# Four-quadrant products in the recurrence levels, and a new order of VectorE's work around them

## What was changed

The first level (b = 2) keeps its products. In the other four, the products of both heads are issued together, once both heads of the earlier level are free, and the second head's products for the even and the odd chunks go to the other half of the partitions than before. VectorE masks the second head in two operations of 64 partitions each, which bring the halves back. On VectorE the next pair's value shift goes from before the masks of level 8 to behind its additions, the unit key from inside level 8 to behind level 16, the rest of the bonus from level 8 to level 16; decayed_a, scaled_b and decayed_b go from levels 16 and 32 to behind the levels, after decayed_key and before the transition's addition.

```diff
--- before.py
+++ after.py
@@ -83,6 +83,7 @@
 STEPS = NQ * QT
 MTILES = S // P
 MUNITS = 2 * MTILES
+CROSSED = (4, 8, 16, 32)
 MU_AMID, MU_BEHIND = {0: 0, 1: 2, 2: 3, 4: 5}, {0: 1, 3: 4}
 MU_SOLVE = len(MU_AMID) + len(MU_BEHIND)
 MU_CHAIN = MU_SOLVE + 1
@@ -1302,6 +1303,18 @@
                         if c == G - 1:
                             full_inc(ins, name)
 
+            def times_inverse_both(p, b):
+
+                names = [f"y{b}_{p}_{h}" for h in range(HEADS)]
+                outs = [take(name, G * C).rearrange("p (c t) -> p c t", c=G) for name in names]
+                for c in range(G):
+                    for q in range(PARITIES):
+                        for h in range(HEADS):
+                            ins = pe.matmul(outs[h][rows(q ^ h), c, :], NT[rows(1 - q), h, c, :],
+                                            XN[rows(1 - q), h, c, :], start=True, stop=True)
+                            if c == G - 1:
+                                full_inc(ins, names[h])
+
             def times_inverse(name, h):
 
                 out = take(name, G * C).rearrange("p (c t) -> p c t", c=G)
@@ -1436,7 +1449,10 @@
                             pe.wait_ge(x_first, p + 1)
                         else:
                             pe.wait_ge(*is_free(f"x{prev}_{p}_{h}"))
-                        times_inverse(f"y{b}_{p}_{h}", h)
+                        if b not in CROSSED:
+                            times_inverse(f"y{b}_{p}_{h}", h)
+                    if b in CROSSED:
+                        times_inverse_both(p, b)
 
                     if p == NP - 1:
                         if b == LEVELS[0]:
@@ -2598,13 +2614,16 @@
                     mean_rest(p - 1)
                 late = p + 1 if p and p + 1 < NP else None
                 for b in LEVELS:
-                    if p + 1 < NP and b == LEVELS[2]:
-                        pair_input(p + 1, "v")
                     for h in range(HEADS):
                         name = f"y{b}_{p}_{h}"
                         vec.wait_ge(*is_full(name))
-                        free_inc(vec.tensor_tensor(Y[:, h], bank(name, G * C).rearrange("p (c t) -> p c t", c=G),
-                                                   mask(f"m{b}", G), ALU.mult), name)
+                        y, m = bank(name, G * C).rearrange("p (c t) -> p c t", c=G), mask(f"m{b}", G)
+                        if h == 0 or b not in CROSSED:
+                            ins = vec.tensor_tensor(Y[:, h], y, m, ALU.mult)
+                        else:
+                            for half in range(2):
+                                ins = vec.tensor_tensor(Y[rows(half), h], y[rows(1 - half)], m[rows(1 - half)], ALU.mult)
+                        free_inc(ins, name)
 
                     if p == NP - 1 and b == LEVELS[0]:
                         gn_centre(p - 1)
@@ -2618,13 +2637,8 @@
                     if late and b == LEVELS[1]:
                         changed_key(late)
                     if p + 1 < NP:
-                        if b == LEVELS[2]:
-                            unit_key(p + 1)
+                        if b == LEVELS[3]:
                             bonus_rest(p + 1)
-                        if b == LEVELS[3]:
-                            decayed_a(p + 1)
-                        if b == LEVELS[4]:
-                            decayed_b(p + 1)
                     for h in range(HEADS):
 
                         if b != LEVELS[-1]:
@@ -2642,6 +2656,8 @@
                     if late and b == LEVELS[1]:
                         decayed_r(late)
                         weights_after(late, "r")
+                    if p + 1 < NP and b == LEVELS[2]:
+                        pair_input(p + 1, "v")
                     if norm_late(p - 1):
                         if b == LEVELS[0]:
                             gn_centre(p - 1)
@@ -2656,7 +2672,7 @@
                         memory_unit(MU_BEHIND.get(LEVELS.index(b)))
 
                     if p + 1 < NP and b == LEVELS[3]:
-                        scaled_b(p + 1)
+                        unit_key(p + 1)
                         bonus(p + 1)
                 def by_pair(x):
                     return x.rearrange("p (c q) t -> p q c t", q=PARITIES)
@@ -2668,6 +2684,9 @@
                         gate(p - 1)
                     if late:
                         decayed_key(late)
+                    decayed_a(p + 1)
+                    scaled_b(p + 1)
+                    decayed_b(p + 1)
                 else:
                     for m in range(PAIR_MIX):
                         weights_low(SPLIT_AT[f"mix{m}"])
```

## The program it belongs to

```python
def delta_rule_scan(r, w, k, v, a, b):
    def step(S, inp):
        r_t, w_t, k_t, v_t, a_t, b_t = inp
        sa = jnp.einsum('bhvk,bhk->bhv', S, a_t)
        S = (S * w_t[:, :, None, :] + sa[..., None] * b_t[:, :, None, :]
             + v_t[..., None] * k_t[:, :, None, :])
        return S, jnp.einsum('bhvk,bhk->bhv', S, r_t)
    ...
    _, y = lax.scan(step, S0, xs)
```

## The kernel as it stood

| what | value |
|---|---|
| time, median of 3 runs | 1070.66 us (1070.43 to 1071.26) |
| the profiled execution's own time | 1070.18 us |
| span of its profile | 1068.4 us |
| TensorE (PE) matmul busy | 1039.6 us, 97% |
| VectorE (DVE) busy | 653.9 us, 61% |
| ScalarE (ACT) busy | 453.0 us, 42% |
| the chain that ended last | PE 76%, DVE 16%, ACT 4%, issue 2% |
| PE busy from 430 to 475 us, of 45.00 | 44.77 us |
| DVE busy from 430 to 475 us, of 45.00 | 34.27 us |

### Its profile

One profiled execution on the slowest core, in us unless ns is written; L12 is line 12 of the kernel. 1 busy time (PEld: TensorE's weight loads), 2 busy tenths in 40 slices (PEclk: granted clock), 3 DMA queues, 4 the chain that ended last, 5 costly groups with the idle time before them and its releaser, 6 DMA issues.

```text
span 1068.4 us, 22579 instructions
## 1 busy us (share of the span) xinstructions
PE 1039.6 (97%) x9816; PEld 823.4 (77%) x9816; DVE 653.9 (61%) x1025; ACT 453.0 (42%) x732; POOL 5.6 (1%) x10
## 2 busy tenths in 40 slices
PE   7999999999999989999999999999999999999998
PEld 5777777676777777777777767787888888888887
DVE  4569999977466665868677667664443223444322
ACT  5455555686335533443535245344432112443111
POOL 0000000000000000000000000000000000000000
PEclk9999999999999999999999999999999999999999
DMA  9912224000532110110110121322222232223230
GB/s 360 377 61 99 79 81 176 1 2 2 197 118 79 60 42 22 43 42 25 39 42 22 42 81 43 124 93 99 99 99 99 99 99 88 93 96 114 89 104 30
DMA packets 26161, 95.01 MB, mean 89 GB/s; under 512 B 2896, under 2 KB 3152, under 8 KB 25552
## 3 DMA queue, kind: packets, MB, share of 16 engines
q1 hardware_dynamic: 26064, 93.57, 25.1%
HBM read 89.36 MB, written 4.19 MB: 88 GB/s over the span
## 4 chain that ended last, share of the span: by engine, by line
PE 76%; DVE 16%; ACT 4%; issue 2%; DMA 1%; SPq 1%; POOL 0%; ACTq 0%; DVEq 0%
PE psum L857 19%; PE psum L858 18%; PE psum L859 18%; DVE work L2067 5%; PE psum L867 3%; PE psum L1310 2%; PE psum L1323 2%; DVE small_temps L2218 1%; PE psum L1045 1%; PE psum L1024 1%; PE psum L1359 1%; PE psum L1382 1%; DMA work<-weights 1%; DVE in_weights_low L2123 1%; PE psum L1110 1%
## 5 line engine op out<-in xcount | busy, mean ns | idle before, releaser
L2123 DVE TENSOR_TENSOR weights_low<-ring,weights_high 128x1024 fp32r<-128x1024 f32 x70 | 85.8, 1226 | 75.3 <-ACT weights_high L1673 75.3
L1673 ACT ACTIVATE weights_high<-ring 128x1024 fp32r<-128x1024 f32 x70 | 73.6, 1052 | 127.5 <-PE psum L859 127.5
L857 PE MATMUL psum<-normed_high,weights_high 128*128 128x512 f32 x256 | 100.2, 391 | 0.2 <-DVE weights_low L2123 0.2
L859 PE MATMUL psum<-normed_high,weights_low 128*128 128x512 f32 x256 | 99.7, 389 | 0.0
L859 PE MATMUL psum<-hidden_high,weights_low 128*128 128x512 f32 x256 | 99.7, 389 | 0.0
L858 PE MATMUL psum<-normed_low,weights_high 128*128 128x512 f32 x256 | 99.6, 389 | 0.0
L858 PE MATMUL psum<-hidden_low,weights_high 128*128 128x512 f32 x256 | 99.6, 389 | 0.0
L857 PE MATMUL psum<-hidden_high,weights_high 128*128 128x512 f32 x256 | 99.6, 389 | 0.0
L2067 DVE SCALAR_TENSOR_TENSOR work<-work,small_sb 128x512 f32<-128x512 f32 x116 | 80.2, 745 | 0.2
L1643 ACT ACTIVATE work<-psum 128x384 f32<-128x384 f32 (+1 forms) x110 | 54.1, 541 | 56.3 <-PE psum L1359 18.8
L857 PE MATMUL psum<-pair_normed_high,pair_weights_high 128*128 128x512 f32 x176 | 75.8, 431 | 0.8 <-DVE normed_low L2127 0.8
(11 more groups left out here) (320 smaller groups left out, 2102.6 us busy)
## 6 DMA issues: line engine op xcount, KB each, us to landing
ring<-weights SPq DMA_DIRECT2D x135, 512.0 KB, 3.7
work<-weights SPq DMA_DIRECT2D x10, 512.0 KB, 12.9
residual<-xT SPq DMA_DIRECT2D x4, 512.0 KB, 7.1
mixed<-weights SPq DMA_DIRECT2D x4, 512.0 KB, 7.8
residual_saved<-residual SPq DMA_DIRECT2D x8, 256.0 KB, 4.4
residual<-residual_saved SPq DMA_DIRECT2D x1, 2048.0 KB, 9.0
outT<-residual SPq DMA_DIRECT2D x8, 256.0 KB, 3.3
tables_sb<-tables SPq DMA_DIRECT2D x1, 1280.0 KB, 10.4
```

Source lines behind the costliest of these rows:

```text
L857: pe.matmul(out, wh, high(k), start=first and n == 0, stop=False)
L859: ins = pe.matmul(out, wl, high(k), start=False, stop=last and n == len(order) - 1)
L1673: act.activation(wsplit(q)[0], room_of(b), ACT.Copy).then_inc(w_high, 1)
L2123: vec.tensor_tensor(low, room_of(b), high.bitcast(F32), ALU.subtract).then_inc(w_low, 1)
```

## On the chip

The edit hardly moved the run time (+0.46%).

The changed kernel takes 1073.59 us (median of 7 runs, 1073.35 to 1075.76) against 1070.4 us (7 runs, 1068.71 to 1071.26); the ratio is 1.0046 with a 95% interval of 1.0037 to 1.0056. The two medians alone give 1.0030, so the change is slower by 0.3 to 0.5 per cent.

What follows compares the result with a forecast made beforehand. TensorE was taken to bound the kernel in the levels. Of 12 us gross, 0.2 us saved in each of pairs 1 to 4, 1.2 in pair 0 and 1.0 in pair 5, about 3 us, gave 1067.7 us (1063.5 to 1072.0).

Steps and rivals of the forecast that it cites:

- The price of the four-quadrant products: In the levels: a level's 32 passes for both heads take an estimated 0.6 us in four quadrants, against 1.15 in two.
- what it gives back: Each crossed level returns about 0.5 us of TensorE; 4 levels in 6 pairs, 12 us gross, of which little should last.
- the net price of the bank wait: Pairs 1 to 4, masked-values product: waiting for the next pair's value shift to free its bank spends the gain, 0.3 us lost.
- the 0.9 us gained is spent and 0.3 lost: Pairs 1 to 4: TensorE arrives near 495.8, but additions (0.9) and shift (0.75) free the bank only near 497.0.
- The halved masking: In each crossed level: VectorE gains one half-masking, 0.4 us, and the second head waits for it.
- Levels 16 and 32 gain 0.5 again, less the later half maskings: Behind the bank wait, these levels gain 0.5 us less later half maskings; 0.2 us saved in each of pairs 1 to 4.
- Pairs 0 and 5: First and last pairs: 1.2 us saved in pair 0, whose banks do not meet, and 1.0 in pair 5.
- The three products behind the solve: Before the transition's addition: 2.06 us of VectorE put where it idles 1.98 us, fitting to about 0.1 us.
- the slower way that the prediction named: VectorE's tail passes its idle time; transition additions and state chain 0.7 us late in five pairs, 1074 us; slower: chance 0.16.

## Review

### Why the prediction was wrong

The prediction was 1067.7 us, with 1063.5 to 1072.0 as its range; the kernel took 1073.6 against 1070.4 before. The sum came out on the wrong side. Below, a time "behind the mark" is counted from the pair's addition of the identity on VectorE, which comes once in every pair, just before its levels. That makes pairs comparable.

**The cause of the loss.** The masked-values product of pairs 1 to 4 goes to the PSUM bank that holds the next pair's values, and the change lets VectorE free that bank only behind level 8's additions. TensorE then idles 1.34 us four times, 5.4 us in all. With that product in another bank and nothing else altered the kernel took 1069.2 us, and the ratio to the kernel before fell from 1.0046 to 0.9994 (0.9983 to 1.0004). VectorE's new order alone, with products and masks as before, took 1074.5 us and has the same four waits. This is shown. That the repaired kernel is not faster has a second cause, also shown: masking the second head in two halves. With one operation in its place, which leaves the values in the crossed halves, and the other bank, it took 1065.4 us, a ratio of 0.9949. With the four-quadrant products and VectorE's old order it was 1074.5 us with the halves and 1067.0 with one operation. What the halved masking costs while the bank wait is still there was not run.

**The price of the four-quadrant products: right; what it gives back: only in part.** The forecast was 0.6 us for 32 passes in place of 1.15, some 12 us gross. Most of the 24 took 0.69 us, 0.46 less, 11 us in all. The Trainium skill says in "TensorEngine Tiling (Array Packing)", section Key Properties, that different tiles of the array load weights and multiply in parallel; the 1.15 and 0.69 us of the same 32 passes agree. Little of it reaches the sum of TensorE's work: between the first and the sixth mark its busy time, for the same 4,784 records, fell from 235.95 to 231.53 us, 4.4 us, where 20 levels should give 9.2. The four-quadrant products also need both heads of the earlier level. In pair 0 they start 4.45 us behind the mark at level 4 where they started at 3.96, and that alone takes back the 0.46 us. The forecast had no term for this.

**The step that failed: the net price of the bank wait.** The forecast named this very wait, with TensorE held until the additions and the shift were done, and took its length nearly right (1.2 us forecast, 1.34 measured). The step that failed is "the 0.9 us gained is spent and 0.3 lost": in pairs 1, 3 and 4 the masked-values product started 15.75 us behind the mark before the change and 16.55 to 16.63 after it, so 0.8 to 0.9 us is lost. The forecast summed the additions' 0.9 us and the shift's 0.75 without a wait before them. Its rows, less the 1.39 us by which the pair that they came from ran late, free the bank 16.03 us behind the mark. Measured in pair 1, the additions waited 0.41 us for TensorE's update of level 8, the shift ended at 16.45, and the product started at 16.59. TensorE itself would have been there at about 15.0 to 15.25, no more than 0.5 to 0.7 us earlier than before, where the forecast had 0.9 (15.04 with the other bank; 15.25 is the end of its work before the 1.34 us).

That pair is pair 2, and it looks unlike the others. Timeline of TensorE before the change, at the mark of that pair (479.58 us):

```profile
479.53 1.10 PE L1300 MATMUL psum<-work 64*64 64x128 f32 x32 [1.17 <-issue]
```

TensorE stood for 1.17 us there with nothing that the profile names, and everything behind it in pair 2 came 1.4 us late. But VectorE's shift came late by as much (14.94 us behind the mark, 13.55 in pair 1), and from the shift's start to the masked-values product it is 2.20 us in both pairs. So the choice of pair is not what went wrong. It only hides the loss in the marks: pair 2 seems to lose nothing, as the changed kernel does not have that idle time. From mark to mark the four pairs lost 3.45 us in sum, where 0.8 saved was forecast.

**The halved masking: mis-sized.** The forecast put it at 0.4 us per level. It costs 0.67 where nothing else separates the operations. One half takes as long as the whole (421 ns at 64x256, 422 at 128x256), and it also gives up the overlap between VectorE operations: full-width masks start 0.33 us apart, the halves one behind the other's end, at 0.43 to 0.46. The Trainium skill has this in "VectorE: DVE Perf Modes", section Two Vector instructions with no wait between them: an operation whose input or output starts in another group of 32 partitions than the one before it on that memory is held until all earlier ones have finished. The starts of this trace agree: in pair 1, level 8, the first head's mask ends at 445.33 us and the first half starts at 445.37. "Levels 16 and 32 gain 0.5 again, less the later half maskings" turned into its contrary. Between the masked-values product and the last update pair 1 lost another 0.32 us (the last update starts 23.65 against 22.49 us behind the mark) and pair 2 0.03. The 0.41 us that pair 3 gained and the 0.25 that pair 4 lost are no more than one idle time of TensorE without a named releaser, in pair 3 before the change and in pair 4 after it.

**Pairs 0 and 5: wrong too, for want of the gain and by the halved masking.** They were to save 1.2 and 1.0 us. Pair 0 lost 0.17 us, mark to mark, and pair 5 lost 0.6 up to its last transitions. In pair 5, where the value shift, the decays and the other moved operations do not occur, the last update started 26.03 us behind the mark before and 26.32 after; with one masking it started at 25.16, so the products would have saved 0.9 and the halves cost 1.2. In pair 0 the new order with products and masks as before took 45.59 us from mark to mark, 0.95 less than before the change, and the four-quadrant products with the halved masks brought that to 46.71; even with one masking and the other bank it was 46.07. There the four-quadrant products gave nothing at all.

**What stays open.** With the other bank and one masking the kernel is about 5 us faster than before, half of the 11 us. The traces name two places where part of the rest goes: the wait for both heads, and in pairs 1 to 4 the sum behind level 16's products, which waits 0.49 us for a VectorE operation that now stands behind the value shift. Neither was tried alone.

**The three products behind the solve: right.** They were to fit into 1.98 us of idle time to about 0.1 us. After the change, pair 1, TensorE's transitions (L1383) and VectorE's three products (L2526, L2537, L2543) with the addition L2696 behind them:

```profile
460.81 0.69 DVE L2526 SCALAR_TENSOR_TENSOR work<-work,t_t 128x512 f32<-128x512 f32 x1
461.53 0.69 DVE L2537 TENSOR_TENSOR work<-work 128x512 f32<-128x512 f32 x1
461.61 1.10 PE L1383 MATMUL psum<-work 64*64 64x128 f32 x32
462.25 0.69 DVE L2543 TENSOR_TENSOR work<-work 128x512 f32<-128x512 f32 x1
...
462.86 0.68 DVE L2696 TENSOR_TENSOR work<-psum,tables_sb 128x512 f32<-128x512 f32 x1
```

Before the change:

```profile
460.53 1.10 PE L1370 MATMUL psum<-work 64*64 64x128 f32 x32
...
461.77 0.69 DVE L2677 TENSOR_TENSOR work<-psum,tables_sb 128x512 f32<-128x512 f32 x1 [1.99 <-PE psum L1370]
```

The addition starts 1.25 us after the transitions start, and it was 1.24 before: no delay, and no idle time left either. Pairs 2 to 4 show the same 1.25. So the slower way that the prediction named (this tail late by 0.7 us in five pairs, 1074 us) gives nearly the time measured and is not what happened.

### What to carry to other kernels

When an order of work is moved, list what each moved operation frees, and for every next tenant of that PSUM bank compare the new freeing time with the time at which TensorE will arrive, which the same change may have made earlier. When such a freeing time is summed from the lengths of the operations ahead of it, ask of each whether it must wait too: here the additions waited for TensorE. Compare repetitions of a loop from a mark inside each, and look for idle times without a named releaser: one of them makes its repetition long and hides a loss, while the distances behind it stay as they are. A product that lands in the wrong half of the partitions is cheap on TensorE, and bringing it back with two half-width operations on VectorE costs more than one extra operation of the same length.

### What the runs showed of the hardware

Two heads' products in four quadrants need 0.69 us for 32 passes where two quadrants need 1.15. VectorE's masking on 64 partitions takes as long as on 128 (421 and 422 ns), and a change of partition half between neighbours costs their overlap, some 0.1 us each time.

TensorE shows idle times in the recurrence that end on nothing the profile names. Before the change they were 1.17 us at the mark of pair 2 and 0.23 inside level 16's products of pair 3; after it 0.40 and 0.54 us inside the products behind the transitions of pairs 1 and 2, and 0.42 inside level 16's update of pair 4. The other kernels had 0.25 to 0.97 us behind the transitions of one or two pairs. What makes them was not tried. Their sums are alike before and after (1.40 and 1.36 us), so they do not carry the result; over all kernels the sums go from 0.38 to 1.40 us, so a difference of 1 us between two of these kernels can come from them.
